# Four attention mixers: 32-bit projections and outputs written as three rounded products each

## The diff under test

Kinds A, B and C of mixer (the first four mixers) get rounded operands. The weights of `w_in` are split in pieces of 256 columns: the high half goes to a free place (`w_hi_*`, or the unused tail of the ring's slot), the low half overwrites the raw weights. A piece's halves are made some items before its first product. h gets a high and a low half (`mT_hi`, `mT_lo`), made as those of the feed-forward blocks are. ScalarE now copies queries out of PSUM without the factor of the normalisation, and the score step multiplies by that factor times the scale (`Q_SCALE`). The output weights are split in four pieces of two rows of tiles on ScalarE; their low halves are made on GpSimd, in pieces of 128x512 after the softmax multiplications of chosen units. The attention output gets a high half on ScalarE and a low half on VectorE. In C value items of 512 columns become items of 256; the order of items in B and C changes, and so do the places of the values in A. B keeps 9 items ahead, C gets 8 in place of 7.

```diff
     def project(q):
         if q >= 3:
             wait_evac(K, pe, b, q - 2)
+        wait_chunk(items[q]["chunk"])
         for k in range(KT):
-            ins = product(q, k)
+            for part in range(3):
+                ins = product(q, k, part)
         ins.then_inc(K.sem.proj, 1)
...
+    def product(q, k, part):
+        turned, out, w, h = operands(q, k)
+        wi, hi = ((0, 0), (1, 0), (0, 1))[part]
+        lhsT, rhs = (w[wi], h[hi]) if turned else (h[hi], w[wi])
+        return nc.tensor.matmul(out, lhsT, rhs, start=k == 0 and part == 0, stop=k == KT - 1 and part == 2)
...
     def output(c, a, half):
-        slot = wait_fill(b["wo_fill"] + c)
+        pe.wait_ge(K.sem.wo_lo, 16 * b["mix"] + 8 * (c + 1))
...
+            nc.tensor.matmul(out, o_hi, high[:, r % 2, cols], start=4 * c + r == 0, stop=False)
+            nc.tensor.matmul(out, o_hi, low[:, r % 2, cols], start=False, stop=False)
+            ins = nc.tensor.matmul(out, o_lo, high[:, r % 2, cols], start=False, stop=4 * c + r == 7)
...
+def act_chunk_high(K, act, b, c):
+    x = b["chunks"][c]
+    raw, high, _, landed = chunk_views(K, b, c)
+    for j in range(3):
+        act.wait_ge(K.sem_raw[j], landed)
+    earlier = [y["last"] for y in b["chunks"][:c] if y["place"] == x["place"] != "tail"]
+    if earlier:
+        act.wait_ge(K.sem.proj, b["item0"] + earlier[-1] + 1)
+    K.nc.scalar.activation(high, raw, ACT.Copy).then_inc(K.sem.mw_hi, 1)
...
+def dve_chunk_low(K, dve, b, c):
+    raw, high, low, _ = chunk_views(K, b, c)
+    dve.wait_ge(K.sem.mw_hi, b["chunk0"] + c + 1)
+    K.nc.vector.tensor_tensor(low, raw, high.bitcast(F32), ALU.subtract).then_inc(K.sem.mw_lo, 1)
...
+def pool_rows_low(K, pool, b, i):
+    c, r, h = i // 4, i // 2 % 2, i % 2
+    raw, high, low, _ = rows_views(K, b, c)
+    pool.wait_ge(K.sem.wo_hi, 4 * b["mix"] + c + 1)
+    K.nc.gpsimd.tensor_tensor(low[:, r, half(h)], raw[:, r, half(h)], high[:, r, half(h)].bitcast(F32), ALU.subtract)\
+        .then_inc(K.sem.wo_lo, 1)
...
     def evacuate_turned(q):
-        if it["form"] != "T":
+        for c, x in enumerate(b["chunks"]):
+            if c > 2 and max(x["first"] - 2, 0) == q:
+                dve_chunk_low(K, dve, b, c)
+        if it["by"] != "dve":
             return
...
     def copy_out(x):
+        if kind != "B":
+            dve.wait_ge(K.sem.oT_high, 8 * b["mix"] + x["u"] + 1)
+            nc.vector.tensor_tensor(quad_of(K.oT_lo[kind], x), src, quad_of(K.oT_hi[kind], x).bitcast(F32),
+                                    ALU.subtract).then_inc(K.sem.oT_sb, 1)
+            return
...
+            b["wo_pool"] = [0, 2, 2, 2, 2, 3, 3, 2]        # A; pieces after unit i
+            b["wo_pool"] = [0] * 12 + [2, 2, 2, 10]        # B
+            b["wo_pool"] = [0, 0, 0, 0, 0, 2, 4, 10]       # C
```

More of the change, by code:

```diff
@@ L203, in __init__ @@
             some("proj evac_act evac_dve")
+        self.mw_hi, self.mw_lo, self.wo_hi, self.wo_lo, self.oT_high, self.oT_low = \
+            some("mw_hi mw_lo wo_hi wo_lo oT_high oT_low")
         self.scores, self.sbias, self.smax, self.sexp, self.coef, self.psc = \
@@ L447, in map_memory, with map_mixers, halves @@
         self.scratch = nc.dram_tensor("bias_rows", (2, NH, DTOEP), F32, kind="Internal").ap()
+    def map_mixers(self, at, start):
+        def halves(name, off):
+            return at(name, [P, 8, SEQ], off, F32R)
+        piece = 8 * KT * SEQ // 2
+        self.raw_low = at("raw_low", [P, RING, SLOT], self.raw_at, F32R)
+        self.raw_high = at("raw_high", [P, RING, SLOT], self.raw_at, F32R)
+        self.mT_hi = halves("mT_hi", self.hT_at)
+        mT_lo = halves("mT_lo", start)
+        mT_lo_b = halves("mT_lo_b", start + 2 * piece // 2)
+        self.mT_lo = {"A": mT_lo, "C": mT_lo, "B": mT_lo_b}
+        spare = at("w_hi_spare", [P, 2 * D], self.pad_at, F32R)
+        first = at("w_hi_first", [P, 2 * D], start, F32R)
+        second = at("w_hi_second", [P, 2 * D], start + piece, F32R)
+        third = at("w_hi_third", [P, 2 * D], start + 2 * piece, F32R)
+        early = at("w_hi_early", [P, 2 * D], self.arena + 10 * 4 * SEQ, F32R)
+        small = at("w_hi_small", [P, KT * 48], start + 17920, F32R)
+        self.w_hi = {"A": dict(e0=second, e1=third, e2=early, e3=first), "C": dict(e0=second, e1=third, e3=first),
+                     "B": dict(e0=first, e1=spare, small=small)}
+        oT_hi = halves("oT_hi", self.arena)
+        oT_lo = halves("oT_lo", self.pad_at)
+        oT_hi_b = halves("oT_hi_b", self.arena + 4 * 8 * SEQ)
+        oT_lo_b = halves("oT_lo_b", self.arena)
+        self.oT_hi = {"A": oT_hi, "C": oT_hi, "B": oT_hi_b}
+        self.oT_lo = {"A": oT_lo, "C": oT_lo, "B": oT_lo_b}
     def SQ(self, x):
@@ L462, in plan @@
         fill = tile = item = unit = sunit = outs = 0
-        split = used = folded = turned = mixers = posts = 0
+        split = used = folded = turned = mixers = posts = chunk = split_mixers = 0
         ev = {"act": 0, "dve": 0}
@@ L491, in plan @@
                 b["loads"], b["items"] = self.mixer_layout(b)
+                if splits(b):
+                    b["f"] = folded
+                    folded += 1
+                    b["chunk0"], b["mix"] = chunk, split_mixers
+                    chunk += len(b["chunks"])
+                    split_mixers += 1
                 for q, it in enumerate(b["items"]):
-                    it["by"] = "dve" if it["form"] == "T" else "act"
+                    it["by"] = "dve" if it["form"] == "T" and not it.get("query") else "act"
                     ev[it["by"]] += 1
@@ L545, in Q, with chunk @@
         def Q(f, r):
-            T(f, 128 * (r % 4), self.qT[:, r, :])
+            T(f, 128 * (r % 4), self.qT[:, r, :], query=True)
+        b["chunks"] = []
+        def chunk(f, c0, place, n=SEQ):
+            mine = [q for q, it in enumerate(items) if it["fill"] == f and c0 <= it["c0"] < c0 + n]
+            b["chunks"].append(dict(fill=f, c0=c0, n=n, place=place, first=mine[0], last=mine[-1]))
+            for q in mine:
+                items[q]["chunk"] = len(b["chunks"]) - 1
         if kind == "A":
@@ L570, in mixer_layout @@
             Q(qs[0], 0)
+            T(win, 128, None, both=6)
+            Q(qs[0], 1)
             N(win, 512, 48, [self.bgate[:, a, :] for a in range(NT)], gate=True)
             N(win, 256, 256, [self.v[:, a, 256:512] for a in range(NT)])
-            T(win, 128, None, both=6)
-            for r in range(1, 8):
+            for r in range(2, 8):
                 Q(qs[r // 4], r)
@@ L583, in mixer_layout @@
             b["steps"] = [[9], [10], [11], [12], [13], [14], [15, 16], [17, 18], [19, 20], [21]]
-            b["need_qk"] = [7, 9, 11, 13, 14, 14, 15, 15]
-            b["need_v"] = [[4, 5]] * 4 + [[16, 17]] * 4
+            chunk(win, 0, "e1")
+            chunk(qs[0], 0, "tail")
+            chunk(win, 512, "small", 48)
+            chunk(win, 256, "e0")
+            chunk(qs[0], 256, "e1")
+            chunk(qs[1], 0, "tail")
+            chunk(qs[1], 256, "e0")
+            chunk(slc, 0, "tail")
+            chunk(slc, 256, "e1")
+            chunk(kvc, 0, "tail")
+            chunk(kvc, 256, "e1")
+            b["need_q"] = [3, 9, 11, 13] * 2
+            b["need_k"] = [0, 0, 2, 2, 14, 14, 15, 15]
+            b["need_v"] = [[6, 7]] * 4 + [[16, 17]] * 4
+            b["wo_place"] = ["tail", "e1", "tail", "e0"]
+            b["wo_act"] = {13: [0], 14: [1], 16: [2], 17: [3]}
+            b["wo_pool"] = [0] * 12 + [2, 2, 2, 10]
             b["cmp_step"] = 10
@@ L598, in mixer_layout, with V @@
                 ks.append(cols(w, (D + 512 * c, 512)))
-            vs.append(cols(w, (2 * D + 512, 512)))
+                vs.append(cols(w, (2 * D + 512 * c, 512)))
             def K(r):
                 T(ks[r // 4], 128 * (r % 4), self.kT[:, r, :])
[L604 to L614, removed]
+            def V(r):
+                c, o = r // 2, 256 * (r % 2)
+                N(vs[c], o, 256, [self.v[:, a, 512 * c + o:512 * c + o + 256] for a in range(NT)])
+            Q(qs[0], 0), K(0), Q(qs[0], 1), K(1), V(0)
+            Q(qs[0], 2), Q(qs[0], 3), K(2), K(3), V(1)
+            Q(qs[1], 4), Q(qs[1], 5), Q(qs[1], 6), Q(qs[1], 7), K(4), K(5), V(2)
+            K(6), K(7), V(3)
+            chunk(qs[0], 0, "tail")
+            chunk(ks[0], 0, "tail")
+            chunk(qs[0], 256, "e0")
+            chunk(vs[0], 0, "tail")
+            chunk(ks[0], 256, "e1")
+            chunk(vs[0], 256, "e0")
+            chunk(qs[1], 0, "tail")
+            chunk(qs[1], 256, "e1")
+            chunk(ks[1], 0, "tail")
+            chunk(vs[1], 0, "tail")
+            chunk(ks[1], 256, "e0")
+            chunk(vs[1], 256, "e1")
+            b["ahead"] = 8
+            b["steps"] = [[8, 9, 10], [11, 12], [13, 14, 15], [16, 17, 18], [19, 20], [21, 22], [23]]
+            b["need_q"] = [2, 7, 13, 15]
+            b["need_k"] = [3, 9, 17, 21]
+            b["need_v"] = [[4, 5], [10, 11], [18, 19], [22, 23]]
```

(122 more changed lines are left out.)

81 lines of the change are left out of this document (61 added, 20 removed).

## The computation

```python
for i in range(DEPTH):                      # 4 layers: kinds A, B, C, A
    g = norm_g[i]
    x = x + 0.5 * rms_norm(swiglu(rms_norm(x, g[0]), ffn_w_in[i, 0], ffn_w_out[i, 0]), g[1])
    hm = rms_norm(x, g[2])
    kind, j = i % N_MIXERS, i // N_MIXERS
    if kind == 0:                           # A: 16 query heads, 2 key heads, window, sinks
        m = sliding_sink_attention(hm, a_w_in[j], a_w_out[j], a_sinks[j], rel_bias)
    elif kind == 1:                         # B: own block, window and compressed keys, gated
        m = nsa_attention(hm, b_w_in[j], b_w_out[j], b_cmp_pos[j], b_cmp_w1[j],
                          b_cmp_w2[j], rel_bias)
    else:                                   # C: 16 query and 16 key heads
        m = moba_attention(hm, c_w_in[j], c_w_out[j], rel_bias)
    x = x + rms_norm(m, g[3])
    x = x + 0.5 * rms_norm(swiglu(rms_norm(x, g[4]), ffn_w_in[i, 1], ffn_w_out[i, 1]), g[5])
# each mixer: p = hm @ w_in;  q, k, v = split(p);  m = softmax(q k^T * scale + bias) v @ w_out
```

## Where the time went without the edit

| | before |
|---|---|
| median of 3 runs | 2689.94 us (2687.75 to 2694.95) |
| profiled execution, span | 2692.0 us |
| TensorE busy (PE) | 2642.6 us, 98% |
| VectorE busy (DVE) | 1687.4 us, 63% |
| ScalarE busy (ACT) | 1239.5 us, 46% |
| GpSimd busy (POOL) | 239.1 us, 9% |
| DMA | 472.33 MB, mean 175 GB/s |
| TensorE in the chain that ended last | 92% of the span |

### Profiler output for the unedited kernel

One profiled execution on the slowest core, in us unless ns is written; L12 is line 12 of the kernel. 1 busy time (PEld: TensorE's weight loads), 2 busy tenths in 40 slices (PEclk: granted clock), 3 DMA queues, 4 the chain that ended last, 5 costly groups with the idle time before them and its releaser, 6 DMA issues.

```text
span 2692.0 us, 36916 instructions
## 1 busy us (share of the span) xinstructions
PE 2642.6 (98%) x13112; PEld 2087.1 (78%) x13112; DVE 1687.4 (63%) x2560; ACT 1239.5 (46%) x1986; POOL 239.1 (9%) x364
## 2 busy tenths in 40 slices
PE   9999999999998999999999999999999999899999
PEld 7887688888874788888768888885888654688887
DVE  6764577777353777775237777745776552577776
ACT  5444544544333545544235455434543222366565
POOL 0001100100111100001010010012000001000000
PEclk9999999999997999999999999999999999999999
DMA  9542455554331555453255546433553322478885
GB/s 322 195 151 88 179 187 187 184 198 159 104 125 62 216 195 191 157 192 136 94 203 196 187 150 221 166 133 144 193 198 114 112 91 73 156 279 287 310 289 196
DMA packets 337244, 472.33 MB, mean 175 GB/s; under 512 B 15632, under 2 KB 275056, under 8 KB 337152
## 3 DMA queue, kind: packets, MB, share of 16 engines
q1 hardware_dynamic: 334464, 464.02, 48.1%
q0 software_dynamic: 2192, 6.94, 0.8%
q10 hardware_dynamic: 496, 0.17, 0.0%
HBM read 470.01 MB, written 1.10 MB: 175 GB/s over the span
## 4 chain that ended last, share of the span: by engine, by line
PE 92%; DVE 4%; ACT 2%; issue 1%; DMA 1%; POOL 0%; SPq 0%; DVEq 0%; ACTq 0%; POOLq 0%
PE psum_all L1298 22%; PE psum_all L1302 12%; PE psum_all L1423 6%; PE psum_all L1350 6%; PE psum_all L1351 6%; PE psum_all L1352 6%; PE psum_all L1499 4%; PE psum_all L1959 4%; PE psum_all L2919 3%; PE psum_all L2900 3%; PE psum_all L2896 3%; PE psum_all L2897 3%; PE psum_all L1426 2%; PE psum_all L2924 1%; PE psum_all L1444 1%; PE psum_all L1463 1%
## 5 line engine op out<-in xcount | busy, mean ns | idle before, releaser
L1298 PE MATMUL psum_all<-hT_both,gu_hi 128*128 128x512 f32 x2688 | 670.9, 391 | 0.3 <-DVE gu_lo L1136 0.3
L1298 PEld LDWEIGHTS psum_all<-hT_both,gu_hi 128*128 128x128 f32 x2688 | 492.8, 188 | 95.4 <-DVE gu_lo L1136 0.6
L1136 DVE TENSOR_TENSOR gu_lo<-raw_ring,gu_hi 128x2048 fp32r<-128x2048 f32 x176 | 402.0, 2286 | 14.1 <-ACT gu_hi L1124 9.6
L1302 PEld LDWEIGHTS psum_all<-hT_both,gu_lo 128*128 128x128 f32 x2688 | 366.7, 190 | 26.2
L1302 PE MATMUL psum_all<-hT_both,gu_lo 128*128 128x256 f32 x2688 | 374.8, 282 | 0.0
L1124 ACT ACTIVATE gu_hi<-raw_ring 128x2048 fp32r (+1 forms) x175 | 334.2, 1912 | 16.1 <-DVE oT L1635 12.2
L1131 ACT ACTIVATE down_hi<-raw_ring 128x1024 fp32r (+1 forms) x240 | 250.6, 1057 | 137.6 <-PE psum_all L1352 108.6
L1143 DVE TENSOR_TENSOR down_lo<-raw_ring,down_hi 128x1024 fp32r<-128x1024 f32 x240 | 292.4, 1218 | 34.1 <-ACT down_hi L1131 34.1
L1350 PE MATMUL psum_all<-down_hi,hidden_hi 128*128 128x512 f32 x704 | 277.2, 394 | 3.3 <-DVE hidden_lo L1230 2.6
L1351 PE MATMUL psum_all<-down_lo,hidden_hi 128*128 128x512 f32 x704 | 276.0, 392 | 0.0
L1352 PE MATMUL psum_all<-down_hi,hidden_lo 128*128 128x512 f32 x704 | 274.0, 389 | 0.0
(11 more groups left out here) (379 smaller groups left out, 3519.4 us busy)
## 6 DMA issues: line engine op xcount, KB each, us to landing
raw_ring<-in_ffn_w_in SPq DMA_DIRECT2D x174, 1024.0 KB, 7.1
raw_ring<-in_w SPq DMA_DIRECT2D x96, 1024.0 KB, 7.8
raw_ring<-in_ffn_w_out SPq DMA_DIRECT2D x88, 1024.0 KB, 9.1
raw_ring<-in_c_w_in SPq DMA_DIRECT2D x12, 768.0 KB, 5.3
raw_ring<-in_w_in SPq DMA_DIRECT2D x10, 768.0 KB, 6.3
gain<-in_norm_g POOLq DMA_DIRECT2D x12, 512.0 KB, 4.0
raw_ring<-in_a_w_in SPq DMA_DIRECT2D x8, 768.0 KB, 5.3
raw_ring<-in_b_w_in SPq DMA_DIRECT2D x8, 768.0 KB, 5.0
```

The lines of the kernel that those rows point to most:

```text
L1136: K.nc.vector.tensor_tensor(K.gu_lo[:, t, :, :], raw_gu(K, slot, t), K.gu_hi[:, t, :, :].bitcast(F32), ALU.subtract).then_inc(K.sem.gu_lo, 1)
L1298: nc.tensor.matmul(out, K.gu_hi[:, t, j, :], K.hT_both[:, k, :, :].rearrange("p c s -> p (c s)"), start=k == 0, stop=False)
L1302: return nc.tensor.matmul(out[:, 0:SEQ], K.gu_lo[:, t, j, :], K.hT_hi[:, k, :], start=False, stop=k == KT - 1)
```

## A guess before measuring

TensorE, busy for 98% of the span, was taken to set the time. Its 50 us less work, less 12 us of new waits, left about 38 us gained: 2652 us, 8 in 10 between 2631 and 2678.

## Timing with the edit

New time over old: 1.015, so slower.

The changed kernel takes 2733.11 us (median of 4, 2729.1 to 2735.78) against 2692.21 us (median of 4, 2687.75 to 2694.95) for the kernel before: a ratio of 1.015, 95% interval 1.0131 to 1.0168. It is 41 us slower.

A forecast was written before the change was run, and what follows sets the result against it.

The forecast's parts named there:

- TensorE's prices: Mixer projections and output: 256-column product 0.432 to 0.356 us, 512-column output product 0.86 to 0.69 us.
- 3 us or 14 us more in all: 32 products of width 128: 3 us added at the 256-column price, 14 at the 32-bit rate in each of three.
- 50 us less work in all: TensorE's products in the four mixers: 50 us less work in all.
- the forecast's own terms: TensorE in the four mixers: -30 us projections, -21 output, about -7 token-form products, narrow ones +3 or +14.
- TensorE sets the time: Around the change TensorE bounds the kernel: busy 98% of the span, 64 of 64 us in the second mixer's middle.
- 12 us of new waits: From late pieces, low halves of h and GpSimd's subtractions: 12 us in all, most in the second mixer.
- delay transposes: GpSimd gets two or three subtractions between successive units' multiplications, delaying transposes; counted within the 12 us of new waits.
- The way to slower: VectorE's splits precede softmax; 24 units in second and third mixers lose 2 us each, narrow products 14: about 2700 us.
- a small chance: For the whole kernel, the chance given to a slower result: 0.07.

## Looking back

### Why the prediction was wrong

The main cause of the 41 us is a loop of waits between VectorE and ScalarE in the two sliding mixers: the maximum of one attention unit's scores, the exponentials, the coefficients, then the next unit's maximum. A turn of it grew from 5.5 to 9.5 us per unit, and these two mixers lost 19.9 and 19.2 us. Two additions share the blame about evenly. One is the order: VectorE's low half of the attention output waits for ScalarE's high half, queued behind a 1.80 us split of output weights. With both halves made by VectorE the kernel took 2699.46 us in place of 2733.11. The other is GpSimd's 64 subtractions of 128x512, beside which VectorE's short steps in the loop took up to 1.2 us in place of 0.17: with them cut to 128x8, which leaves out the low half of the output weights, it took 2701.08 us. With both edits it took 2676.22 us against 2692.32 before. Put alone into the kernel before, ScalarE's part cost 25 us and GpSimd's 33.

- **TensorE's prices: right.** The forecast had 0.356 us for a rounded product by 256 columns in place of 0.432 (measured 0.358). The output's matmuls took 0.23 us each in the chain where the clock was full, as forecast. For the 32 products 128 wide it left two prices open, 3 us or 14 us more in all (three times their 0.25 us would make 16), and took about the middle, 50 us less work in all. The cheaper came true (0.113 us per matmul); with it the forecast's own terms sum to 55. With both edits TensorE was busy for 42.8 us less than before, at nearly the same mean clock (0.985 and 0.988).
- **"TensorE sets the time": the step that failed.** It was read from the busy share, 98%. In the sliding mixers a turn took 5.5 us, filled by TensorE (3.46 us of projection, and about 0.6 to 1.0 us each of scores, transposes and values, in the chain). A second loop, through VectorE's and ScalarE's softmax steps, has a length of its own of 5.2 to 5.5 us: the changed kernel's first two turns, which run through those two engines alone and hold neither addition, show it. Two nearly equal bounds look like one full engine. When TensorE's share shrank, the turn could not shrink with it, and every addition to the softmax loop counted in full.
- **12 us of new waits "most in the second mixer": mis-sized and misplaced.** An estimate of what they came to: 50 us less work and 41 us more time make about 90. They were sized by busy time (VectorE 38.52 of 64 us in the second mixer), which says how much work fits, not in what order it waits. The sliding mixers lost 19.9 and 19.2 us; the second mixer gained 2.6 us and the third 0.0. The forecast did not follow VectorE's wait for ScalarE's high half at all: 23.4 us of waits in the first sliding mixer.
- **GpSimd's subtractions between the softmax multiplications "delay transposes": right engine, wrong victim.** The dearer effect was on VectorE. Three of its 128x4 steps per unit took 12.9 us in the first sliding mixer's attention, 5.3 us with the subtractions cut and 5.5 us in the kernel before.
- **The way to slower** was named as splits queued in VectorE's order in the second and third mixers. It was the output's halves on ScalarE and GpSimd's pieces, in the sliding mixers. That the forecast gave slower a small chance does not make this its case.
- **The clock followed the loss and added little.** From 260 to 290 us TensorE was busy for 18.21 us and its granted clock was 0.61, against 1.00 before. The chain runs through VectorE and ScalarE there, without TensorE; only behind the loop do eight transposes and six matmuls at the lower clock cost about 2 of the 19.9 us. With both edits the clock in the same stretch was 1.00 again.

Of the forecast 50 us less of TensorE's work, 16 us show in the time once both causes are out. Why the other 34 did not come was only read from the chain, not tried. In the third mixer, with both edits, the first piece whose weights land late passes through 7.46 us of DMA, 1.92 us on ScalarE and 2.29 us on VectorE in a row, where TensorE had used the weights as they landed. In the second mixer splits on VectorE stand in the chain three times, 2.2 to 2.3 us each.

### What to carry to other kernels

A full engine does not prove that the other chains have slack: measure one turn of each loop (here from one maximum to the next, 5.5 us) against the full engine's work in that turn before giving its neighbours work. When a producer's output is split between two in-order engines, look at what stands ahead of the first half in its queue and behind the second half in the other; one engine for both halves cost 0.42 us more per unit and gained 34 us. Short VectorE steps on a critical loop paid here for the GpSimd instruction beside them, up to its full length; the trace of the kernel before had shown it, in one step whose mean was twice that of its neighbours.

### What the runs showed of the hardware

- A VectorE step of 128x4 elements (0.16 to 0.18 us alone) took 1.20 us beside a GpSimd subtraction of 128x512, and ended with it. Its extra time counts as busy in the profile, not as idle: it is seen only in the mean of its group.
- GpSimd's subtraction of two 128x512 tensors took 1.26 to 1.33 us, where its multiplication of 128x512 by broadcast coefficients took 1.04.
- A rounded matmul of 128 columns took 0.113 us, nearly what one of 256 took (0.119 us).
- TensorE's granted clock fell in ten microseconds in which it was busy for 6.33, and stood at 0.50 from 270 to 290 us. Where the clock was low an output matmul took 0.43 us in the chain, in place of 0.23.
